# A depthwise 3x3 convolution in a gated feed-forward: eight taps on VectorE from PSUM, or five on VectorE and three on GpSimd from a padded SBUF copy

## The chip, the cores and the metric

One core of one Trainium2 chip runs the whole program. The time is the device time of one execution in microseconds. A profile is one such execution, recorded by the hardware profiler.

## The reference

Two transformer-like blocks run one after the other on 512 tokens of width 1024 (8 rows of 64 in a grid), in float32. The second block ends with a feed-forward whose gate half passes a 3x3 depthwise convolution over the grid, with zeros outside:

```python
def conv_ffn(u, w_up, conv_w, conv_b, w_down, rows, cols):
    a, g = jnp.split(u @ w_up, 2, axis=-1)
    g = grid_dwconv(g, conv_w, conv_b, rows, cols)
    return (jax.nn.silu(g) * a) @ w_down
```

The hidden width is 2816, that is 22 tiles of 128 channels. All else in the reference is the same before and after the change.

## The kernel before

Activations lie with channels on the 128 partitions and the 512 tokens in the free dimension. A matmul in float32 accuracy is made of three: each weight unit (128 output channels, 8 x 128 inputs) is split by ScalarE into a high part (`split_hi`, L472) and by VectorE into a low part (`split_lo`, L478), and TensorE adds high x high, high x low and low x high (`split_matmuls`, L489), 24 matmuls of 128x512 per unit. The split weights `wsp` have two buffers, the raw weights `wraw` four, which SyncE fills.

The up stage has 44 units, in the order gate 0, value 0, gate 1, value 1 and so on; one pair is one hidden tile. Four units, two pairs (j = 0 and 1), make one round of the loop, in PSUM banks 0 to 3. Each engine runs its own hand-written program, in order, with counting semaphores between them:

- TensorE (`pairs`, L739): per unit it waits for the low weights (`w_lo`) and then for its bank: for a gate unit until `h_cv` says that the convolution two pairs back has been read out of PSUM, for a value unit until `h_val` says the same of the product. Each finished unit adds one to `w_done`.
- ScalarE (`up_four`, L1234): after a gate unit it copies nine taps (`dert`, L1239), writes the centre tap times the gate into `cva` (L1242), splits the high part of the unit two ahead (L472), and writes the high part of the previous pair's `hid` (L1232). After a value unit it splits again, waits for `h_cv` (the taps are done) and takes the SiLU into `sl` (L1254).
- VectorE (`up_four`, L1868): after a gate unit it splits the low part of the unit two ahead (L478), adds eight taps to `cva` one after the other, each reading a shifted, cropped window of the gate in PSUM (`stt`, recorded as L1410; 441, 448 or 504 elements), and writes the low part of the previous `hid` (L1865). After a value unit it splits again and writes `hv` = value x `sl` (L1891). Between dependent operations of one engine stands a wait on its own semaphore (`own`).
- GpSimd: nothing between its share of the norm ahead of the stage (`scaled(6, ...)`) and the sums of squares in the down stage (`sums(7)`).

Then the down stage multiplies `hid` (22 tiles, high and low) by the down weights in 16 units of 33 matmuls. It waits for `hid` tiles 0 to 10 in its first unit and 11 to 21 in its second.

Other lines that are read below: L509, a multiply of a raw weight unit by a broadcast column, on VectorE and on GpSimd; L1351 and L1352, adds on GpSimd; L1297, GpSimd's running sum of squares; L1305, a product on GpSimd; L1784 (VectorE) and L1385, L1386 (GpSimd), products of spectra in an earlier stage.

Of the kernel before, what the change touches and what calls it, by code (L numbers as in the profile page):

```python
# [22 lines left out]
ALU = mybir.AluOpType  # L23
ACT = mybir.ActivationFunctionType

P = 128
D = 1024
KT = D // P
# [7 lines left out]
FT = FFN // P  # L36
NCHUNK = 6
MODU = NCHUNK * KT
GRID_W = 64
ROWS = L // GRID_W  # L40
# [77 lines left out]
def build(nc, xT, ctxT, cols, mats, w, rope, dist, posT, fw, fwout, decay, fwd, inv, out):  # L118
    def sb(name, at, shape, dt=F32):
        return nc.alloc_sbuf_tensor_at(name, shape, dt, offset=BASE + at)  # L120

    with ExitStack() as stack:
        BASE = (nc.sbuf_base + 63) // 64 * 64
        K = 1024
# [72 lines left out]
        hid = sb("hid", o_r, [P, 2, FT, L], F32R)  # L197
        sl = sb("sl", o_t, [P, 2, L])
        hv = sb("hv", o_t + 4 * K, [P, 2, L])
        cva = sb("cva", o_t + 14 * K, [P, 2, ROWS, GRID_W])  # L200

        fwdt = sb("fwdt", o_r, [P, 4, 2, 256])
        invt = sb("invt", o_r + 8 * K, [P, 4, 2, 256])
# [33 lines left out]
        def der(name, i=0, n=1):  # L237
            return dert[:, DER[name] + i:DER[name] + i + n]

        def sem(name):  # L240
            return stack.enter_context(nc.semaphore(name))
# [44 lines left out]
        g_sq, g_var, g_ln, g_h = sem("g_sq"), sem("g_var"), sem("g_ln"), sem("g_h")  # L286
        g_hi = sem("g_hi")

        h_sl, h_val, h_hi, h_lo, h_cv = sem("h_sl"), sem("h_val"), sem("h_hi"), sem("h_lo"), sem("h_cv")
        h_tp = sem("h_tp")  # L290
        h_ct = sem("h_ct")

        k_h, k_ab, k_hp, k_col, k_f, k_e, k_k = (sem("k_h"), sem("k_ab"), sem("k_hp"), sem("k_col"), sem("k_f"),
                                                 sem("k_e"), sem("k_k"))
# [15 lines left out]
        NV = 5  # L310
        NROPE = 13

        SIDE_TAPS = (3, 5, 0, 1, 2, 6, 7, 8)

        def shifted(tap):

            dy, dx = tap // 3 - 1, tap % 3 - 1
            to = (slice(max(0, -dy), ROWS - max(0, dy)), slice(max(0, -dx), GRID_W - max(0, dx)))
            of = (slice(max(0, dy), ROWS - max(0, -dy)), slice(max(0, dx), GRID_W - max(0, -dx)))
            return to, of  # L320

        PE_SUMS = (3, 5)

# [141 lines left out]
        def split_hi(act, name, i, r=None):  # L465

            o, g, n = ORD[name] + i, START[name] + i, WIDTH[name]
            k = 0 if r is None else r
            act.wait_ge(wload[g % RAW], k * 16 + 16 * (g // RAW + 1))
            if o >= 2:  # L470
                act.wait_ge(w_done, k * RAW + (o - 1))
            nc.scalar.activation(wsp[:, o % 2, 0, 0:n], wraw[:, g % RAW, 0:n], ACT.Copy).then_inc(w_hi, 1)  # L472
# [43 lines left out]
        def _(pe):  # L516
# [222 lines left out]
            def pairs(name, normed, free_a, base_a, free_b, base_b):  # L739

                def four(i, first):
                    for u in range(4):
                        pe.wait_ge(w_lo, i * 4 + (ORD[name] + u + 1))
                        if not first:
                            free, base = (free_a, base_a) if u % 2 == 0 else (free_b, base_b)
                            pe.wait_ge(free, i * 2 + (base + u // 2 - 1))
                        split_matmuls(pe, ORD[name] + u, PS[:, u, :], H, range(KT), 0, True, True,
                                      (n_h, normed) if first and u == 0 else None).then_inc(w_done, 1)
                four(0, True)  # L750
                with pe.Fori(1, FT // 2) as i:
                    four(i, False)
# [122 lines left out]
                split_matmuls(pe, ORD["hy_out"] + n, PS[:, n % 2, :], H, range(KT), 0, True, True,  # L875
                              (i_h, 0) if n == 0 else None).then_inc(w_done, 1)
            total(6)
            pairs("up", 4 * KT, h_cv, 0, h_val, FT)
            down("down", FT, n_x, 3 * KT)
            total(7)  # L880

# [2 lines left out]
        def _(act):  # L884
# [341 lines left out]
                high(6, kt, H[:, 0, kt, :], mod2_col(3, kt))  # L1226

            def up_high(i, j):

                act.wait_ge(h_val, i * 2 + (FT + j + 1))
                SC.activation(hid[:, 0, i * 2 + j, :], hv[:, j % 2, :], ACT.Copy).then_inc(h_hi, 1)  # L1232

            def up_four(i, first, last):  # L1234
                for u in range(4):
                    act.wait_ge(w_done, i * 4 + (ORD["up"] + u + 1))
                    j = u // 2
                    if u % 2 == 0:
                        SC.activation(der("taps", 9 * j, 9), colt[:, bass.ds(i * 18 + (COL["conv_w"] + 9 * j), 9)],  # L1239
                                      ACT.Copy).then_inc(h_tp, 1)  # L1240

                        SC.activation(cva[:, j, :, :].rearrange("p a b -> p (a b)"), PS[:, u, :], ACT.Copy,  # L1242
                                      scale=colt[:, bass.ds(i * 18 + (COL["conv_w"] + 9 * j + 4), 1)]).then_inc(h_ct, 1)
                    if not (last and u >= 2):
                        split_hi(act, "up", u + 2, i)
                    else:
                        split_hi(act, "down", u - 2)
                    if u % 2 == 0:
                        if not (first and u == 0):
                            up_high(i, j - 1)  # L1250
                    else:
                        act.wait_ge(h_cv, i * 2 + (j + 1))
                        act.wait_ge(h_val, i * 2 + (FT + j - 1))
                        SC.activation(sl[:, j, :], cva[:, j, :, :].rearrange("p a b -> p (a b)"), ACT.Silu,  # L1254
                                      bias=colt[:, bass.ds(i * 2 + (COL["conv_b"] + j), 1)]).then_inc(h_sl, 1)
# [26 lines left out]
        def _(pool):  # L1282
# [3 lines left out]
            def sums(k, n=L, kts=range(KT)):  # L1286

                for kt in kts:
                    q = k * KT + kt
                    pool.wait_ge(n_sq, q + 1)  # L1290
                    if kt == 0:
                        if k >= 2:
                            pool.wait_ge(n_ss, totals(k - 1))
                        PL.tensor_copy(acc_of(k), sqb[:, q % 2, 0:n]).then_inc(n_acc, 1)  # L1294
                    else:
                        pool.wait_ge(n_acc, q)
                        PL.tensor_tensor(acc_of(k), acc_of(k), sqb[:, q % 2, 0:n], ALU.add).then_inc(n_acc, 1)  # L1297

            def scaled(k, src, gain, n=L, kts=range(KT)):

                pool.wait_ge(n_rs, k + 1)
                for kt in [kt for kt in kts if kt % 4 == 3]:
                    t = k * KT + kt
                    wait_buffer(pool, t)
                    own(PL.tensor_tensor(tb[:, t % 4, 0:n], src[:, kt, 0:n], root_of(k), ALU.mult))  # L1305
                    PL.tensor_scalar(tb[:, t % 4, 0:n], tb[:, t % 4, 0:n], der(gain, kt), None,
                                     ALU.mult).then_inc(n_t[1], 1)
# [86 lines left out]
                PL.tensor_tensor(kk[:, 3, :], zpP[:, 0, :], zpP[:, 1, :], ALU.subtract).then_inc(z_w, 1)  # L1394
            sums(6)
            scaled(6, X, "a_ffn2")
            sums(7)
            pool.wait_ge(n_rs, 8)
            for kt in (3, 7):
# [5 lines left out]
        def _(dve):  # L1405
# [3 lines left out]
            def stt(o, a, s, b, op0=ALU.mult, op1=ALU.add):  # L1409
                return VE.scalar_tensor_tensor(out=o, in0=a, scalar=s, in1=b, op0=op0, op1=op1)  # L1410
# [448 lines left out]
            lows(6, 4 * KT, H, lambda kt: mod2_col(3, kt), X, "a_ffn2", range(5, KT))  # L1859

            def up_low(i, j):

                dve.wait_ge(h_hi, i * 2 + (FT + j + 1))
                VE.tensor_tensor(hid[:, 1, i * 2 + j, :], hv[:, j % 2, :], hid[:, 0, i * 2 + j, :].bitcast(F32),  # L1865
                                 ALU.subtract).then_inc(h_lo, 1)

            def up_four(i, first, last):  # L1868
                for u in range(4):
                    if not (last and u >= 2):  # L1870
                        split_lo(dve, "up", u + 2, i)
                    else:
                        split_lo(dve, "down", u - 2)
                    j = u // 2
                    if u % 2 == 0:
                        dve.wait_ge(h_tp, i * 2 + (j + 1))
                        dve.wait_ge(h_ct, i * 2 + (j + 1))
                        gate = PS[:, u, :].rearrange("p (a b) -> p a b", b=GRID_W)
                        for tap in SIDE_TAPS:
                            (ty, tx), (fy, fx) = shifted(tap)  # L1880
                            ins = stt(cva[:, j, ty, tx], gate[:, fy, fx], der("taps", 9 * j + tap), cva[:, j, ty, tx])
                            if tap != SIDE_TAPS[-1]:
                                own(ins)
                        ins.then_inc(h_cv, 1)
                        if not (first and u == 0):
                            up_low(i, j - 1)
                    else:
                        dve.wait_ge(w_done, i * 4 + (ORD["up"] + u + 1))
                        dve.wait_ge(h_sl, i * 2 + (FT + j + 1))
                        dve.wait_ge(h_lo, i * 2 + (FT + j - 1))  # L1890
                        VE.tensor_tensor(hv[:, j, :], PS[:, u, :], sl[:, j, :], ALU.mult).then_inc(h_val, 1)  # L1891
            own.enter(0, 2 * (len(SIDE_TAPS) - 1))
            up_four(0, True, False)
            with dve.Fori(1, FT // 2 - 1) as i:
                own.repeat(i)
# [156 lines left out]
```

## Time and profile before

| | us |
|---|---|
| median of three runs | 1850.58 |
| lowest and highest | 1827.86, 1852.89 |
| the profiled execution | 1852.89 |
| its span | 1851.0 |
| TensorE, VectorE, ScalarE, GpSimd busy over the span | 1676.9, 1037.1, 547.6, 453.1 |
| mean granted clock of TensorE | 0.895 |

The page gives busy time per engine, the span in 40 equal slices with tenths of busy time, and the chain of work that ended last, followed back from the last instruction. Line numbers are those of the kernel. A record's time runs from its start to its end, waits for inputs inside the operation included; records of one engine can overlap a little. PEclk is the granted TensorE clock as a share of 2.4 GHz.

### The profile page before, as it was taken

What the parts mean: (1) busy time and instruction counts of PE and PEld (TensorE: products, weight loads), DVE (VectorE), ACT (ScalarE), POOL (GpSimd) and SP (SyncE); (2) the same over time, 40 slices, a digit from 0 to 9 for tenths busy, and PEclk for the clock granted to TensorE, in tenths of its full rate; (3) what the DMA queues carried; (4) which work ended last, traced back from release to release, by engine and by line L of the source; (5) the groups of instructions that cost most, each with busy time, mean ns of one, the idle gap of its engine ahead of it and who ended that gap; (6) DMA issues with size and microseconds to landing.
All of it is one profiled execution on the core that took longest, in us unless ns stands there. A gap on an engine that the chain in (4) does not pass through costs nothing.

```text
span 1851.0 us, 18751 instructions
## 1 busy us (share of the span) xinstructions
PE 1676.9 (91%) x6630; PEld 1228.7 (66%) x6630; DVE 1037.1 (56%) x1185; ACT 547.6 (30%) x758; POOL 453.1 (24%) x318
## 2 busy tenths in 40 slices
PE   7699979999989987999999987999858799999996
PEld 6588655545544564888888842688437588888884
DVE  7724756866686426333332257466695488878322
ACT  2422331212221444222322234223104433333221
POOL 4500016775577223000001135000370300000002
PEclk9999985855585797999999988999979899999998
DMA  6211223432343221323232220232001132233321
GB/s 246 99 58 48 78 101 124 136 127 91 109 134 123 79 80 35 103 91 102 91 116 99 92 85 6 91 98 95 11 1 57 57 101 92 91 98 112 110 78 46
DMA packets 43458, 165.97 MB, mean 90 GB/s; under 512 B 4843, under 2 KB 5419, under 8 KB 42316
## 3 DMA queue, kind: packets, MB, share of 16 engines
q1 hardware_dynamic: 43404, 165.27, 27.0%
q8 instruction: 32, 0.52, 0.1%
q14 instruction: 22, 0.18, 0.0%
HBM read 163.15 MB, written 2.10 MB: 89 GB/s over the span
## 4 chain that ended last, share of the span: by engine, by line
PE 79%; DVE 10%; POOL 4%; ACT 3%; issue 2%; DMA 1%; SPq 0%; DVEq 0%; ACTq 0%; POOLq 0%
PE PS L489 57%; PE PS L668 4%; PE PS L659 4%; PE PS L640 3%; PE PS L677 3%; DVE tb L1410 1%; PE PS L649 1%; PE PS L780 1%; PE PS L866 1%; PE PS L538 1%; PE PS L564 1%; POOL acc L1297 1%; DVE H L1410 1%; POOL tb L1305 1%; DVE zpD L1784 1%
## 5 line engine op out<-in xcount | busy, mean ns | idle before, releaser
L489 PE MATMUL PS<-H,wsp 128*128 128x512 f32 x3600 | 844.3, 396 | 36.8 <-DVE H L1410 26.2
L489 PEld LDWEIGHTS PS<-H,wsp 128*128 128x128 f32 x3600 | 681.8, 190 | 195.3 <-issue 28.3
L478 DVE TENSOR_TENSOR wsp<-wraw,wsp 128x1024 fp32r<-128x1024 f32 (+1 forms) x182 | 237.3, 1305 | 527.8 <-ACT wsp L472 527.7
L472 ACT ACTIVATE wsp<-wraw 128x1024 fp32r<-128x1024 f32 (+1 forms) x182 | 202.6, 1115 | 573.0 <-PE PS L489 570.0
L489 PE MATMUL PS<-hid,wsp 128*128 128x512 f32 x1056 | 239.7, 389 | 0.0
L489 PEld LDWEIGHTS PS<-hid,wsp 128*128 128x128 f32 x1056 | 198.2, 188 | 41.2
L1294 POOL COPY acc<-sqb 128x512 f32<-128x512 f32 x5 | 5.0, 1003 | 599.9 <-ACT sqb L1274 257.7
L1410 DVE SCALAR_TENSOR_TENSOR cva<-PS,dert,cva 128x441 f32<-128x441 f32 (+2 forms) x176 | 122.3, 695 | 5.5
L1297 POOL TENSOR_TENSOR acc<-acc,sqb 128x512 f32<-128x512 f32 x35 | 57.6, 1646 | 227.8 <-ACT sqb L1274 93.3
L1036 ACT ACTIVATE Pb<-PS,smx 128x768 f32<-128x768 f32 x32 | 28.8, 901 | 274.7 <-DVE smx L1596 274.7
L659 PE MATMUL PS<-PT,V 128*64 128x128 f32 x384 | 79.7, 388 | 23.5 <-ACT PT L1043 23.5
L659 PEld LDWEIGHTS PS<-PT,V 128*64 128x64 f32 x384 | 69.6, 204 | 35.1 <-ACT PT L1043 27.3
L1343 POOL TENSOR_TENSOR strip<-ea,distt 128x896 f32<-128x896 f32 x8 | 19.5, 2443 | 271.3 <-ACT ec L1005 271.3
L668 PE MATMUL PS<-QR,KR 64*128 64x512 f32 x96 | 80.8, 934 | 0.0
L509 POOL TENSOR_TENSOR mprod<-wraw,dert 128x1024 f32<-128x1024 f32 x40 | 76.7, 1917 | 2.5
L1565 DVE TENSOR_REDUCE msum<-mprod 128x128 f32<-128x1024 f32 x40 | 76.5, 1912 | 0.3
L677 PE MATMUL PS<-pr,V 128*64 128x512 f32 x96 | 73.8, 862 | 0.0
L640 PE MATMUL PS<-KA,QA 64*128 64x256 f32 (+1 forms) x128 | 71.1, 692 | 2.9 <-ACT Pb L1036 2.3
L1591 DVE TENSOR_REDUCE mxr<-PS 128x1 f32<-128x768 f32 x32 | 30.7, 958 | 75.5 <-PE PS L640 75.4
L640 PEld LDWEIGHTS PS<-KA,QA 64*128 64x128 f32 x128 | 29.3, 252 | 63.7 <-issue 60.0
L1351 POOL TENSOR_TENSOR mprod<-mprod 128x512 f32<-128x512 f32 x40 | 61.0, 1525 | 3.1
L509 DVE TENSOR_TENSOR mprod<-wraw,dert 128x1024 f32<-128x1024 f32 x40 | 57.4, 1435 | 0.3
(243 smaller groups left out, 1713.8 us busy)
## 6 DMA issues: line engine op xcount, KB each, us to landing
wraw<-w_mod_b SPq DMA_DIRECT2D x80, 512.0 KB, 3.6
wraw<-w_ffn_in SPq DMA_DIRECT2D x44, 512.0 KB, 3.4
wraw<-w_up SPq DMA_DIRECT2D x44, 512.0 KB, 3.4
wraw<-w_hy_in SPq DMA_DIRECT2D x24, 512.0 KB, 3.5
wraw<-w_w_in SPq DMA_DIRECT2D x22, 512.0 KB, 3.5
wraw<-w_ffn_out SPq DMA_DIRECT2D x16, 704.0 KB, 4.0
wraw<-w_down SPq DMA_DIRECT2D x16, 704.0 KB, 4.0
wraw<-w_mod_a SPq DMA_DIRECT2D x16, 512.0 KB, 4.7
```

The lines of the kernel that those rows point to most:

```text
L472: nc.scalar.activation(wsp[:, o % 2, 0, 0:n], wraw[:, g % RAW, 0:n], ACT.Copy).then_inc(w_hi, 1)
L478: nc.vector.tensor_tensor(wsp[:, o % 2, 1, 0:n], wraw[:, g % RAW, 0:n], wsp[:, o % 2, 0, 0:n].bitcast(F32), ALU.subtract).then_inc(w_lo, 1)
L489: mm = nc.tensor.matmul(psum, wsp[:, o % 2, a, wk * P:(wk + 1) * P], h[:, b, kt, :], start=first and kt == kts[0] and (a, b) == (0, 0), st ...
L509: ops.tensor_tensor(mprod[:, e, :].rearrange("p (k n) -> p k n", n=P), wraw[:, g % RAW, 0:U1].rearrange("p (k n) -> p k n", n=P), dert[:, ...
L640: mm = nc.tensor.matmul(PS[:, bank, 0:b - a], QA[lo:lo + HD, t, qt * P:(qt + 1) * P], KA[lo:lo + HD, a:b], start=True, stop=True)
L659: mm = nc.tensor.matmul(PS[lo:lo + HD, 4, qt * P:(qt + 1) * P], V[:, kt, lo:lo + HD], PT[:, s % 2, kt * P:(kt + 1) * P], start=kt == 0, st ...
L668: nc.tensor.matmul(PS[:, 5, :], KR[lo:lo + HD, h // 2, kt * P:(kt + 1) * P], QR[lo:lo + HD, h // 2, :], start=True, stop=True).then_inc(r_ ...
L677: nc.tensor.matmul(PS[lo:lo + HD, 6, :], V[:, kt, P + h * HD:P + (h + 1) * HD], pr[:, r % 2, :], start=kt == 0, stop=kt == 5).then_inc(r_p ...
L1297: PL.tensor_tensor(acc_of(k), acc_of(k), sqb[:, q % 2, 0:n], ALU.add).then_inc(n_acc, 1)
L1351: own(PL.tensor_tensor(pm[:, 0:512], pm[:, 0:512], pm[:, 512:1024], ALU.add))
L1410: return VE.scalar_tensor_tensor(out=o, in0=a, scalar=s, in1=b, op0=op0, op1=op1)
L1565: VE.tensor_reduce(msum[:, m % 8, :], mprod[:, 0, :].rearrange("p (k n) -> p n k", n=P), mybir.AxisListType.X, ALU.add).then_inc(m_sum[0], 1)
```

## The change

The gate is copied by ScalarE from PSUM into a padded SBUF tile `gb` (10 x 66 for each of the two pairs of a round; its border is set to zero once by VectorE ahead of the stage), so that every tap reads a whole 8 x 64 window. VectorE adds taps 0, 1, 2, 3 and 5 into `cva`. GpSimd multiplies taps 6, 7 and 8 by their broadcast columns and adds them up in `cvb`, with `cvt` for a product on its way; VectorE then adds `cvb` to `cva`. ScalarE's weight split moves ahead of its other steps after a gate unit. TensorE's wait for a gate bank is now for `h_ct` (the centre tap was read out of PSUM) and not for the whole convolution. `h_cv` now counts one for the zeroed border and one per finished convolution.

```diff
         cva = sb("cva", o_t + 14 * K, [P, 2, ROWS, GRID_W])
+        PW = GRID_W + 2
+        gb = sb("gb", o_t + 8 * K, [P, 2, ROWS + 2, PW])
+        cvb = sb("cvb", o_t + 18 * K, [P, ROWS, GRID_W])
+        cvt = sb("cvt", COLB, [P, ROWS, GRID_W])
...
+        DVE_TAPS, POOL_TAPS = (0, 1, 2, 3, 5), (6, 7, 8)
...
-            pairs("up", 4 * KT, h_cv, 0, h_val, FT)
+            pairs("up", 4 * KT, h_ct, 0, h_val, FT)
...
+            act.wait_ge(h_cv, 1)
...
                     act.wait_ge(w_done, i * 4 + (ORD["up"] + u + 1))
-                    j = u // 2
-                    if u % 2 == 0:
-                        SC.activation(der("taps", 9 * j, 9), ...
-                        SC.activation(cva[:, j, :, :]..., PS[:, u, :], ACT.Copy, ...
                     if not (last and u >= 2):
                         split_hi(act, "up", u + 2, i)
                     else:
                         split_hi(act, "down", u - 2)
+                    j = u // 2
                     if u % 2 == 0:
+                        if not (first and u == 0):
+                            act.wait_ge(h_cv, i * 2 + j)
+                        SC.activation(gb[:, j, 1:ROWS + 1, 1:GRID_W + 1],
+                                      PS[:, u, :].rearrange("p (a b) -> p a b", b=GRID_W), ACT.Copy).then_inc(h_g, 1)
+                        SC.activation(der("taps", 9 * j, 9), ...
+                        SC.activation(cva[:, j, :, :]..., PS[:, u, :], ACT.Copy, ...
                         if not (first and u == 0):
                             up_high(i, j - 1)
                     else:
-                        act.wait_ge(h_cv, i * 2 + (j + 1))
+                        act.wait_ge(h_cv, i * 2 + (j + 2))
...
+            def up_two(i):
+                for j in range(2):
+                    pool.wait_ge(h_g, i * 2 + (j + 1))
+                    pool.wait_ge(h_tp, i * 2 + (j + 1))
+                    pool.wait_ge(h_cv, i * 2 + (j + 1))
+                    for n, tap in enumerate(POOL_TAPS):
+                        dy, dx = tap // 3, tap % 3
+                        src = gb[:, j, dy:dy + ROWS, dx:dx + GRID_W]
+                        wcol = der("taps", 9 * j + tap)
+                        own(PL.tensor_tensor((cvt if n else cvb)[:, :, :], src,
+                                             wcol.unsqueeze(2).to_broadcast([P, ROWS, GRID_W]), ALU.mult))
+                        if n:
+                            ins = PL.tensor_tensor(cvb[:, :, :], cvb[:, :, :], cvt[:, :, :], ALU.add)
+                        if 0 < n < len(POOL_TAPS) - 1:
+                            own(ins)
+                    ins.then_inc(h_cp, 1)
...
+            dve.wait_ge(n_h, 5 * KT)
+            VE.memset(gb[:, :, :, :], 0.0).then_inc(h_cv, 1)
...
                     if u % 2 == 0:
+                        dve.wait_ge(h_g, i * 2 + (j + 1))
                         dve.wait_ge(h_tp, i * 2 + (j + 1))
                         dve.wait_ge(h_ct, i * 2 + (j + 1))
-                        for tap in SIDE_TAPS:
-                            (ty, tx), (fy, fx) = shifted(tap)
-                            ins = stt(cva[:, j, ty, tx], gate[:, fy, fx], der("taps", 9 * j + tap), cva[:, j, ty, tx])
...
-                        ins.then_inc(h_cv, 1)
+                        for tap in DVE_TAPS:
+                            dy, dx = tap // 3, tap % 3
+                            own(stt(cva[:, j, :, :], gb[:, j, dy:dy + ROWS, dx:dx + GRID_W],
+                                    der("taps", 9 * j + tap), cva[:, j, :, :]))
                         if not (first and u == 0):
                             up_low(i, j - 1)
                     else:
+                        dve.wait_ge(h_cp, i * 2 + (j + 1))
+                        VE.tensor_tensor(cva[:, j, :, :], cva[:, j, :, :], cvb[:, :, :], ALU.add).then_inc(h_cv, 1)
```

## Rows read from the trace of the kernel before

**Rows 1.** The page: busy time by engine, and VectorE's row of its slices.
```profile
PE 1676.9 (91%) x6630; PEld 1228.7 (66%) x6630; DVE 1037.1 (56%) x1185; ACT 547.6 (30%) x758; POOL 453.1 (24%) x318
...
DVE  7724756866686426333332257466695488878322
```

**Rows 2.** Windows: length; busy of PE, PEld, DVE, ACT, POOL; clock, DMA share, GB/s.
```profile
1477.00:1720.00 243.00, 243.00 (x1067) 198.70 (x1066) 198.95 (x263) 90.93 (x133) 0.00 (x0) 1.00 0.30 97
...
1460.00:1480.00 20.00, 11.90 (x36) 8.65 (x37) 14.30 (x16) 9.99 (x14) 8.54 (x4) 0.69 0.12 42
```

**Rows 3.** The chain that ended last, in order of time: start, us, what.
```profile
1461.72 0.03 issue
...
1476.52 356.13 PE PS L489 x1563
...
1834.23 0.07 issue
```

**Rows 4.** The tile `hv`: ns min/median/max, first and last start in us.
```profile
L1670 DVE TENSOR_TENSOR hv<-PS,sl x22: 683/684/684, 734.2 to 963.4; 128x512 f32<-128x512 f32 x22
L1891 DVE TENSOR_TENSOR hv<-PS,sl x22: 681/684/689, 1487.3 to 1719.0; 128x512 f32<-128x512 f32 x22
```

**Rows 5.** Timeline of the stage's start and one pair: start, us, engine, idle before.
```profile
1475.71 0.75 DVE L1410 SCALAR_TENSOR_TENSOR H<-tb,dert,H 128x512 fp32r<-128x512 f32 x1 [1.12 <-ACT H L909]
...
1478.20 1.05 ACT L472 ACTIVATE wsp<-wraw 128x1024 fp32r<-128x1024 f32 x1
...
1545.05 1.23 DVE L478 TENSOR_TENSOR wsp<-wraw,wsp 128x1024 fp32r<-128x1024 f32 x1 [1.77 <-ACT wsp L472]
1546.20 5.80 DVE L1410 SCALAR_TENSOR_TENSOR cva<-PS,dert,cva 128x504 f32<-128x504 f32 x8
...
1551.92 0.68 DVE L1865 TENSOR_TENSOR hid<-hv,hid 128x512 f32 x1
1552.22 0.73 ACT L1254 ACTIVATE sl<-cva,colt 128x512 f32<-128x512 f32 x1 [2.44 <-DVE cva L1410]
1552.52 1.22 DVE L478 TENSOR_TENSOR wsp<-wraw,wsp 128x1024 fp32r<-128x1024 f32 x1
1553.65 0.68 DVE L1891 TENSOR_TENSOR hv<-PS,sl 128x512 f32<-128x512 f32 x1
1554.16 0.21 ACT L1239 ACTIVATE dert<-colt 128x9 f32 x1 [1.22 <-PE PS L489]
1554.28 0.69 ACT L1242 ACTIVATE cva<-PS,colt 128x512 f32<-128x512 f32 x1
```

**Rows 6.** GpSimd's operations by source line, and one group with its idle time.
```profile
L509 POOL TENSOR_TENSOR mprod<-wraw,dert x40: 1901/1907/2120, 275.0 to 608.8; 128x1024 f32<-128x1024 f32 x40
L1351 POOL TENSOR_TENSOR mprod<-mprod x40: 1261/1272/2299, 277.0 to 610.8; 128x512 f32<-128x512 f32 x40
L1297 POOL TENSOR_TENSOR accc<-accc,sqb x7: 723/727/1658, 54.3 to 60.5; 128x256 f32<-128x256 f32 x7
...
L1352 POOL TENSOR_TENSOR mprod<-mprod 128x256 f32<-128x256 f32 x40 | 40.3, 1007 | 3.1
```

**Rows 7.** VectorE's line 1410 with two SBUF inputs.
```profile
L1410 DVE SCALAR_TENSOR_TENSOR H<-tb,dert,H x32: 734/739/1766, 72.8 to 1475.7; 128x512 fp32r<-128x512 f32 x32
```

**Rows 8.** Timeline of VectorE and GpSimd from 1321 us.
```profile
1321.06 0.69 DVE L1784 TENSOR_TENSOR zpD<-zs,KS 128x512 f32<-128x512 f32 x1
...
1321.67 1.76 DVE L1410 SCALAR_TENSOR_TENSOR zpD<-zs,colt,KS 128x512 f32<-128x512 f32 x1
1322.84 1.71 POOL L1386 TENSOR_TENSOR zpP<-zs,KS 128x512 f32<-128x512 f32 x1
1323.35 1.75 DVE L1784 TENSOR_TENSOR zpD<-zs,KS 128x512 f32<-128x512 f32 x1
...
1325.02 1.75 DVE L1410 SCALAR_TENSOR_TENSOR zpD<-zs,colt,KS 128x512 f32<-128x512 f32 x1
```

**Rows 9.** Timeline of GpSimd from 1469 us.
```profile
1469.43 3.51 POOL L1305 TENSOR_TENSOR tb<-X,rstd 128x512 f32<-128x512 f32 x1 [4.39 <-DVE H L1410]
```

More of the change, by code:

```diff
@@ L287, in build @@
         g_hi = sem("g_hi")
-        h_sl, h_val, h_hi, h_lo, h_cv = sem("h_sl"), sem("h_val"), sem("h_hi"), sem("h_lo"), sem("h_cv")
+        h_sl, h_val, h_hi, h_lo, h_g, h_cv = (sem("h_sl"), sem("h_val"), sem("h_hi"), sem("h_lo"), sem("h_g"),
+                                              sem("h_cv"))
         h_tp = sem("h_tp")
         h_ct = sem("h_ct")
+        h_cp = sem("h_cp")
         k_h, k_ab, k_hp, k_col, k_f, k_e, k_k = (sem("k_h"), sem("k_ab"), sem("k_hp"), sem("k_col"), sem("k_f"),
@@ L311, in build @@
         NROPE = 13
[L313 to L320, printed above, removed]
+        DVE_TAPS, POOL_TAPS = (0, 1, 2, 3, 5), (6, 7, 8)
         PE_SUMS = (3, 5)
@@ L1236, in up_four @@
                     act.wait_ge(w_done, i * 4 + (ORD["up"] + u + 1))
+                    if not (last and u >= 2):
+                        split_hi(act, "up", u + 2, i)
+                    else:
+                        split_hi(act, "down", u - 2)
                     j = u // 2
                     if u % 2 == 0:
+                        if not (first and u == 0):
+                            act.wait_ge(h_cv, i * 2 + j)
+                        SC.activation(gb[:, j, 1:ROWS + 1, 1:GRID_W + 1],
+                                      PS[:, u, :].rearrange("p (a b) -> p a b", b=GRID_W), ACT.Copy).then_inc(h_g, 1)
                         SC.activation(der("taps", 9 * j, 9), colt[:, bass.ds(i * 18 + (COL["conv_w"] + 9 * j), 9)],
@@ L1243, in up_four @@
                                       scale=colt[:, bass.ds(i * 18 + (COL["conv_w"] + 9 * j + 4), 1)]).then_inc(h_ct, 1)
[L1244 to L1247, printed above, removed]
-                    if u % 2 == 0:
                         if not (first and u == 0):
@@ L1396, in _ @@
             scaled(6, X, "a_ffn2")
+            def up_two(i):
[14 more added lines that the diff above has]
+                    ins.then_inc(h_cp, 1)
+            with pool.Fori(0, FT // 2) as i:
+                own.enter(i, 4 * (len(POOL_TAPS) - 1))
+                up_two(i)
+            own.leave(FT // 2)
             sums(7)
@@ L1875, in up_four @@
                     if u % 2 == 0:
+                        dve.wait_ge(h_g, i * 2 + (j + 1))
                         dve.wait_ge(h_tp, i * 2 + (j + 1))
                         dve.wait_ge(h_ct, i * 2 + (j + 1))
-                        gate = PS[:, u, :].rearrange("p (a b) -> p a b", b=GRID_W)
-                        for tap in SIDE_TAPS:
-                            (ty, tx), (fy, fx) = shifted(tap)
-                            ins = stt(cva[:, j, ty, tx], gate[:, fy, fx], der("taps", 9 * j + tap), cva[:, j, ty, tx])
-                            if tap != SIDE_TAPS[-1]:
-                                own(ins)
-                        ins.then_inc(h_cv, 1)
+                        for tap in DVE_TAPS:
+                            dy, dx = tap // 3, tap % 3
+                            own(stt(cva[:, j, :, :], gb[:, j, dy:dy + ROWS, dx:dx + GRID_W],
+                                    der("taps", 9 * j + tap), cva[:, j, :, :]))
                         if not (first and u == 0):
@@ L1891, in up_four @@
                         VE.tensor_tensor(hv[:, j, :], PS[:, u, :], sl[:, j, :], ALU.mult).then_inc(h_val, 1)
-            own.enter(0, 2 * (len(SIDE_TAPS) - 1))
+            own.enter(0, 2 * len(DVE_TAPS))
             up_four(0, True, False)
```

## The prediction

> **What bounds the kernel now.** I read the page's busy shares and slices first [rows 1]: TensorE is the busy engine (91%), and in the slices from 1481 us on VectorE stands at 7 and 8 tenths. The chain that ended last [rows 3] says the same: from 1476.52 it lies for 356 us on one matmul line, and nothing of the convolution is on it. So work taken off VectorE here can give almost nothing. The up stage does 22 pairs (gate unit, value unit); the products `hv` start 22 times from 1487.3 to 1719.0 [rows 4], 231.7/21 = 11.03 us a pair. The same matmuls in the first block's stage, whose VectorE is mostly free, start their `hv` from 734.2 to 963.4 [rows 4], 10.91 us a pair. That 0.12 us a pair, 2.6 us in all, is all that a lighter VectorE could give back in this stage.
>
> One pair in order of time [rows 5]: VectorE runs the gate-side split (from 1545.05), eight taps (from 1546.20, 5.80 us), the `hid` low part, the value-side split (from 1552.52) and the `hv` product (ends at 1554.33), 9.3 of 11 us. The value-side split is 1.22 us long and ends at 1553.74, some 0.4 us before ScalarE is released by the next finished gate unit (1554.16), so little slack is left for that split before; behind it the next split waits 1.77 us for ScalarE.
>
> **What the change removes.** Three of eight taps leave VectorE and the five that stay read `gb` in SBUF over all 512 elements. Before, a tap cost 5.80/8 = 0.725 us with `cva` and PSUM as inputs. The nearest rows for two SBUF inputs are the modulation's, 0.74 us in the record [rows 7]. So alone, five taps are 3.7 us and the added sum (as the other 512-wide tensor ops, 0.68) brings them to 4.4, against 5.8. TensorE waits for `h_ct` instead of `h_cv` before reusing a gate bank; it did not stand for that wait before, so nothing is won.
>
> **What it adds in front.** The fill of `gb` (1,320 elements) follows VectorE's last H tile and holds up ScalarE's first steps of the stage. Bound from below nothing, from above 1320/1024 of a 1.22 us split, 1.6 us. ScalarE's first split came at 1478.20, behind two small activations that now come behind it [rows 5]; H ended at 1476.46, so the fill is over by 1478.1, and the cost is nothing. Without this cover it would be 1.6 us. ScalarE gains one 0.69 us copy per pair, 22 x 0.69 = 15 us on an engine that is busy 91 of 243; it is in the loop below. There are no new DMAs, and SyncE's queue passes nothing.
>
> **What it adds on GpSimd.** Per pair three multiplies by a broadcast column and two adds, chained. An undisturbed add of 512 is 1.26 us [rows 6]; of 256, 0.72 us; that is 0.19 us fixed and 0.54 us for 256 more elements. The multiply by a broadcast column has a row at 1,024 elements, median 1.91 us [rows 6]; with the same fixed part, 512 cost 0.19 + 1.72/2 = 1.05 us. Bounds: half of the row, 0.95, and the add's 1.26. I take 1.05, as it is the same operation. Together 3 x 1.05 + 2 x 1.26 = 5.7 us, and four own waits at 0.08 (3.1 us idle over 40, [rows 6]): 6.0 us.
>
> **What they do to each other.** This decides. At 1321 us both engines run 512-wide ops with two SBUF inputs each [rows 8]: the first VectorE op takes 0.69 us, the next ones 1.75, against 0.68 to 0.75 alone, and GpSimd's take 1.71 against 1.26. Starts on VectorE step by 1.67 to 1.68 us. They take turns, and one turn of each costs 1.67 us. Before, the taps had only one SBUF input and GpSimd was silent, so this kernel never paid it in this stage. Now taps, sum, low part and both splits all have two. The Trainium skill, "SBUF — State Buffer", section "SBUF: two separate sides", says that a VectorE op with two SBUF inputs and a GpSimd op that reads SBUF exclude each other, for the whole instruction. The turns agree on exclusion; by whole instructions a turn would be 0.74 + 1.26 = 2.00 us, and by the row it is 1.67. I use the row, and the larger number is a rival below.
>
> **The loop that sets the new pace**, from the end of one gate-side split to that of the next pair:
> - five turns. Those with an add 1.67; those with a multiply 0.21 less (1.26 - 1.05), 1.46: 3 x 1.46 + 2 x 1.67 = 7.72 us. GpSimd's first multiply can start when the split ends, since ScalarE's gate copy and taps (0.69 + 0.21) fall under it; the first tap waits for it.
> - low part 0.68, value-side split 1.22 and the sum 0.69, all on VectorE: 2.59. The GpSimd part is done by then; VectorE is the one that is late.
> - SiLU on ScalarE 0.73, then ScalarE's next weight split 1.05, which is queued behind the SiLU: 1.78. The `hv` product (0.68) lies under the latter.
> - the gate-side split 1.22.
> - five handoffs between engines. The chain's own, from ScalarE's `rstd` to VectorE and from its square to GpSimd, are 0.03 and 0.07 us [rows 3]; at 0.05: 0.25.
>
> Sum 7.72 + 2.59 + 1.78 + 1.22 + 0.25 = 13.56 us against 11.03: 2.53 a pair. TensorE then waits for the value unit's weights, whose split stands behind all five taps. The first pair starts as before, so 21 extended pairs: 53 us. At the end the first unit of the down stage (33 matmuls) covers the last pair's `hv` and `hid`; its second unit waits for a split behind the last taps, and I add 1 us. The profiled execution is 1852.9 us (span 1851.0 and 1.9 around it), 2.3 above the median 1850.6: 1852.9 + 54 = **1907 us**.
>
> Within this case, multiplies at 0.95 take 0.3 off the loop (1901), at 1.26 add 0.6 (1920). If turns with multiplies were also 0.2 shorter, 12.7 a pair: 1888. Its own range is 1890 to 1925.
>
> **Rivals.**
> *A, no slower (chance 0.12).* The engines do not disturb each other much, because waits between taps leave GpSimd room. Then GpSimd's chain is the longest loop: 6.0 + sum 0.68 + SiLU 0.73 + split 1.05 + copy 0.69 + taps 0.21 + handoffs 0.25 = 9.6 us, below TensorE's 10.91: 1850 to 1853 us. It decides if the loop stays under 11.03, that is if five turns cost less than 5.2 us, 1.04 a turn. For it: before, only 9.3 us of VectorE's pair were used. Against it: the turns of 1.67 [rows 8], and all work with two SBUF inputs summed, turns 7.72, low part 0.68, two splits 2.44 and sum 0.69, which is 11.5 us.
>
> *B, much slower (chance 0.2).* Either each holds the inputs for its whole record: five turns are 5 x 0.74 + 3 x 1.05 + 2 x 1.26 = 9.4, the loop 15.2. Or VectorE's queued ops keep GpSimd out: at 1469.43 one GpSimd product took 3.51 us, over 2 us more than alone [rows 9]. If taps, low part and split (3.7 + 0.68 + 1.22) all pass after one multiply, four GpSimd ops (4.6 and 0.3 of waits) follow bare: 1.05 + 5.6 + 4.9 + 0.69 + 1.78 + 1.22 + 0.25 = 15.5. In both, 4.2 to 4.5 more a pair: 1941 to 1947 us. Against it: each tap waits for the one before, which gives GpSimd an opening at each, as in [rows 8].
>
> *C, TensorE's clock falls (chance 0.1).* It would stand idle about 2.5 us a pair. Where it was idle for a good part of a stretch (1460 to 1480: busy 11.9 of 20) the mean clock was 0.69 [rows 2], a mix of the two levels 1.2 and 2.4 GHz. The conv loop leaves TensorE's units some room, since each pair needs 10.91 of 13.56. Only under a mean of 0.80 does it decide; at 0.75 a pair is 10.91/0.75 = 14.5, and the time 1852.9 + 21 x 3.5 = 1927 us.
>
> The forecast itself has 0.5; the remaining 0.08 lie on both sides of it. The range **1880 to 1945** leaves out A, and the upper edge of B. This kernel's measurement can tell about 2% from no change, 37 us, so 1888 is the bound: slower is forecast, B, C and most of the rest, 0.84; within 2% is A and the forecast's lower edge, 0.15; faster by over 2% 0.01, since TensorE is full and 2.6 us is all there is.
>
> **What would show each step.** In the new profile the 22 `hv` starts should be 13.6 us apart; VectorE's tap records 1.4 to 1.8 us instead of 0.74 (rival A: near 0.74); GpSimd's ops 1.4 to 1.8, not 1.05 and 1.26 (one of over 3 us speaks for B); TensorE should wait some 2.5 us a pair for VectorE's value-side split; ScalarE's SiLU should wait for VectorE's sum, and that sum not for GpSimd (if it does, B). The first split of the stage should start near 1478.2; the 110 us of the down stage should not change. The prediction is wrong if tap records are undisturbed, or if turns are far from 1.5 us.

## The result, and the profile after

| | before | after |
|---|---|---|
| median, us | 1851.7 | 1901.0 |
| lowest to highest | 1827.9 to 1856.0 | 1881.9 to 1910.2 |
| ratio, 95% interval | | 1.029, 1.022 to 1.037 |
| span of the profiled execution | 1851.0 | 1889.4 |
| starts of the up stage's `hv`, first to last | 1487.3 to 1719.0 | 1474.3 to 1758.8 |
| us per pair (that over 21) | 11.03 | 13.55 |

The ratio is over fast executions alone, and one further execution of the changed kernel, in a slow state at 3959 us, is in none of these figures.

The kernel is slower by 49 us in the medians; 1907 was forecast, in a range of 1880 to 1945. The spread within each kernel is some 28 us, and a good part of it lies outside the changed code. The tile `hv` shows this, since its first line belongs to the first block, which is the same in both kernels. Columns: ns min/median/max, first and last start in us.

```profile
L1696 DVE TENSOR_TENSOR hv<-PS,sl x22: 681/684/685, 717.3 to 946.5; 128x512 f32<-128x512 f32 x22
L1920 DVE TENSOR_TENSOR hv<-PS,sl x22: 691/692/693, 1474.3 to 1758.8; 128x512 f32<-128x512 f32 x22
```

Against [rows 4] the first block's `hv` starts 17 us earlier (717.3 for 734.2) and the up stage's 13 us earlier. In the other runs below this start lies between 717 and 735 us as well. So the up stage is compared by its own pace, from first to last `hv`: 284.5 us against 231.7, 52.8 more. From VectorE's last H tile (1476.46 before, 1459.94 after) to the end of the span it is 374.5 against 429.5, 55 us more; 54 were worked out.

The stage in windows, to be read beside [rows 2]: busy us and counts of PE, PEld, DVE, ACT, POOL, then the clock.

```profile
1474.00:1759.00 285.00, 246.84 (x1021) 196.45 (x1020) 251.42 (x211) 93.50 (x148) 156.47 (x105) 0.96 0.25 81
```

TensorE was busy all of its 243 us and is now busy 247 of 285. VectorE is busy 251 us instead of 199, although it has three taps fewer. The tiles `cva`, `gb` and `cvb` show why (columns as above):

```profile
L1436 DVE SCALAR_TENSOR_TENSOR cva<-gb,dert,cva x110: 1412/1420/1668, 1463.8 to 1753.4; 128x512 f32<-128x512 f32 x110
L1412 POOL TENSOR_TENSOR cvt<-gb,dert x44: 1369/1374/1378, 1464.8 to 1751.5; 128x512 f32<-128x512 f32 x44
L1412 POOL TENSOR_TENSOR cvb<-gb,dert x22: 1437/1448/1856, 1463.3 to 1746.4; 128x512 f32<-128x512 f32 x22
L1415 POOL TENSOR_TENSOR cvb<-cvb,cvt x44: 1612/1619/1626, 1466.2 to 1752.9; 128x512 f32<-128x512 f32 x44
```

No single tap of the 110 was undisturbed: the shortest took 1.41 us, where such an operation alone takes 0.74 [rows 7]. GpSimd's adds took 1.62 where 1.26 is the undisturbed time [rows 6]. One pair in order of time, to be read beside [rows 5] (start, us, engine, idle before and its releaser):

```profile
1597.39 1.44 POOL L1412 TENSOR_TENSOR cvb<-gb,dert 128x512 f32<-128x512 f32 x1 [5.69 <-ACT dert L1248]
1597.96 7.72 DVE L1436 SCALAR_TENSOR_TENSOR cva<-gb,dert,cva 128x512 f32<-128x512 f32 x5
1598.91 1.37 POOL L1412 TENSOR_TENSOR cvt<-gb,dert 128x512 f32<-128x512 f32 x1
1600.36 1.61 POOL L1415 TENSOR_TENSOR cvb<-cvb,cvt 128x512 f32<-128x512 f32 x1
...
1602.05 1.38 POOL L1412 TENSOR_TENSOR cvt<-gb,dert 128x512 f32<-128x512 f32 x1
...
1606.02 0.69 DVE L1894 TENSOR_TENSOR hid<-hv,hid 128x512 f32 x1 [0.34 <-DVE cva L1436]
1606.63 1.22 DVE L477 TENSOR_TENSOR wsp<-wraw,wsp 128x1024 fp32r<-128x1024 f32 x1
1607.77 0.68 DVE L1916 TENSOR_TENSOR cva<-cva,cvb 128x512 f32<-128x512 f32 x1
...
1608.66 0.72 ACT L1258 ACTIVATE sl<-cva,colt 128x512 f32<-128x512 f32 x1 [5.76 <-DVE cva L1916]
1609.29 1.05 ACT L471 ACTIVATE wsp<-wraw 128x1024 fp32r<-128x1024 f32 x1
1609.51 0.69 DVE L1920 TENSOR_TENSOR hv<-PS,sl 128x512 f32<-128x512 f32 x1 [1.06 <-ACT sl L1258]
...
1610.37 1.23 DVE L477 TENSOR_TENSOR wsp<-wraw,wsp 128x1024 fp32r<-128x1024 f32 x1 [0.17 <-ACT wsp L471]
```

Five taps take 7.72 us, more than the eight of before (5.80). GpSimd's starts step by 1.45 us after a multiply (1598.91 to 1600.36) and by 1.69 us after an add (1600.36 to 1602.05): one operation of each engine per step. The sum at 1607.77 waits for nothing; GpSimd had finished at 1605.1. TensorE's wait is for the split that stands behind all five taps. The waits of TensorE from 1488 to 1760 us (us in total, times, longest us), of which 1.0 us, once, belongs to the down stage:

```profile
PE PS L488 <- DVE wsp L477: 36.1, 20, 2.4
```

### The profile page after: what moved, and what is told of

Its sections match the earlier page's. It is cut to its first block and busy times, and to the rows that moved or that the text cites. A ratio compares the mean times of both kernels' runs of the same rounds, so it can differ in the third digit from the quotient of the medians.

```text
span 1889.4 us, 18991 instructions
## 1 busy us (share of the span) xinstructions
PE 1666.4 (88%) x6630; PEld 1220.6 (65%) x6630; DVE 1104.0 (58%) x1142; ACT 555.6 (29%) x780; POOL 621.0 (33%) x428
## 5 line engine op out<-in xcount | busy, mean ns | idle before, releaser
L488 PE MATMUL PS<-H,wsp 128*128 128x512 f32 x3600 | 859.5, 400 | 77.3 <-DVE wsp L477 45.1
L1436 DVE SCALAR_TENSOR_TENSOR cva<-gb,dert,cva 128x512 f32<-128x512 f32 x110 | 166.8, 1517 | 3.8
L658 PE MATMUL PS<-PT,V 128*64 128x128 f32 x384 | 74.4, 369 | 25.8 <-ACT PT L1042 25.8
L658 PEld LDWEIGHTS PS<-PT,V 128*64 128x64 f32 x384 | 64.7, 193 | 37.9 <-ACT PT L1042 31.4
L667 PE MATMUL PS<-QR,KR 64*128 64x512 f32 x96 | 75.0, 870 | 0.1
L1412 POOL TENSOR_TENSOR cvb<-gb,dert 128x512 f32<-128x512 f32 x22 | 32.2, 1465 | 125.3 <-ACT dert L1248 125.3
L1415 POOL TENSOR_TENSOR cvb<-cvb,cvt 128x512 f32<-128x512 f32 x44 | 71.2, 1619 | 3.4
L1389 POOL TENSOR_TENSOR zpP<-zs,KS 128x512 f32<-128x512 f32 x8 | 12.6, 1581 | 173.2 <-DVE zs L1802 172.8
L639 PE MATMUL PS<-KA,QA 64*128 64x256 f32 (+1 forms) x128 | 64.9, 638 | 2.9 <-ACT Pb L1035 2.3
```

Source lines behind the costliest of these rows:

```text
L488: mm = nc.tensor.matmul(psum, wsp[:, o % 2, a, wk * P:(wk + 1) * P], h[:, b, kt, :], start=first and kt == kts[0] and (a, b) == (0, 0), st ...
L639: mm = nc.tensor.matmul(PS[:, bank, 0:b - a], QA[lo:lo + HD, t, qt * P:(qt + 1) * P], KA[lo:lo + HD, a:b], start=True, stop=True)
L658: mm = nc.tensor.matmul(PS[lo:lo + HD, 4, qt * P:(qt + 1) * P], V[:, kt, lo:lo + HD], PT[:, s % 2, kt * P:(kt + 1) * P], start=kt == 0, st ...
L667: nc.tensor.matmul(PS[:, 5, :], KR[lo:lo + HD, h // 2, kt * P:(kt + 1) * P], QR[lo:lo + HD, h // 2, :], start=True, stop=True).then_inc(r_ ...
L1415: ins = PL.tensor_tensor(cvb[:, :, :], cvb[:, :, :], cvt[:, :, :], ALU.add)
```

## The experiments

Two theories stood against each other at first. *Turns*: VectorE's operations with two SBUF inputs and GpSimd's take turns, and a loop of VectorE's work, the SiLU and a weight split sets the pace. *Waits*: the engines hardly disturb each other, and VectorE stands waiting for GpSimd's partial sum. Two further suspects are that a tap read from the padded SBUF copy is slow in itself, and that the new order on ScalarE costs. Each experiment is read by its pace, the starts of `hv` over 21, in one profile. Times of whole runs stand beside it, but most are single ones, and the kernel before, run again on the same occasions, took anything from 1825 to 1856 us: they tell little by themselves. A *turn* below is the time from one GpSimd operation's start to the next one's while VectorE runs its taps.

| | us per pair | profiled or single run, us |
|---|---|---|
| before | 11.03 | 1852.9 |
| the changed kernel | 13.55 | span 1889.4 |
| no partial sum on VectorE | 11.68 | 1872.6 |
| eight taps on VectorE from SBUF, no GpSimd | 10.99 | 1853.6 |
| five taps from PSUM, three on GpSimd | 11.06 | 1840.3 |
| before, with ScalarE's new order | 10.96 | 1839.6 |
| GpSimd's operations half as large | 11.17 | 1843.6 |
| gate split ahead of the SiLU and `hv` | 12.18 | 1867.0 |
| GpSimd fills instead of multiplies | 10.94 | 1851.4 |
| six taps on VectorE, two on GpSimd | 12.76 | 1891.2 |

**Without the partial sum on VectorE.** The last tap signals that the convolution is done; two waits keep `gb` and `cvb` free of overwriting.

```diff
-                            own(stt(cva[:, j, :, :], gb[...], der("taps", 9 * j + tap), cva[:, j, :, :]))
+                            ins = stt(cva[:, j, :, :], gb[...], der("taps", 9 * j + tap), cva[:, j, :, :])
+                            if tap != DVE_TAPS[-1]:
+                                own(ins)
+                        ins.then_inc(h_cv, 1)
...
-                        dve.wait_ge(h_cp, i * 2 + (j + 1))
-                        VE.tensor_tensor(cva[:, j, :, :], cva[:, j, :, :], cvb[:, :, :], ALU.add).then_inc(h_cv, 1)
```

> The changed kernel, but VectorE neither waits for GpSimd's partial sum nor adds it (taps 6 to 8 are left out of the result; GpSimd still computes them). Turns theory (each VectorE op with two SBUF inputs and each GpSimd op take turns): tap records stay near 1.5 us in the mean and GpSimd's near 1.37 and 1.62; the loop loses the sum (0.69) and the SiLU and ScalarE's split, which now lie beside VectorE's work: 7.7 + 0.7 + 1.2 + 0.7 + 1.2 = 11.5 to 11.8 us between hv starts (13.55 in the changed kernel), stage about 37 us shorter. Wait theory (what costs is VectorE waiting for a late partial sum, ops undisturbed): taps near 0.75 us and 11.0 us a pair.

```profile
L1439 DVE SCALAR_TENSOR_TENSOR cva<-gb,dert,cva x110: 1412/1421/1677, 1485.0 to 1735.2; 128x512 f32<-128x512 f32 x110
L1924 DVE TENSOR_TENSOR hv<-PS,sl x22: 676/679/681, 1493.7 to 1738.9; 128x512 f32<-128x512 f32 x22
```

These are rows of the tiles `cva` and `hv` of that run. 11.68 us a pair, and the taps are as long as in the changed kernel (1.42) with nobody waiting for GpSimd. The theory of waits falls. The pace is 1.87 us shorter, about what the loop loses: the sum (0.68), and VectorE's idle times for the SiLU and for ScalarE's split (1.06 and 0.17 in the pair above), since these no longer stand between VectorE's steps.

**All eight taps on VectorE from the padded copy.**

```diff
-        DVE_TAPS, POOL_TAPS = (0, 1, 2, 3, 5), (6, 7, 8)
+        DVE_TAPS, POOL_TAPS = (0, 1, 2, 3, 5, 6, 7, 8), ()
...
-            with pool.Fori(0, FT // 2) as i:
-                own.enter(i, 4 * (len(POOL_TAPS) - 1))
-                up_two(i)
-            own.leave(FT // 2)
```

(and the sum is gone and the last tap signals, as above)

> The changed kernel with all eight taps on VectorE from the padded SBUF copy, GpSimd idle, no sum. Turns theory: taps fall to 0.75 us each although they read SBUF, 6.2 us for eight, and the pair is TensorE-bound again: 10.9 to 11.0 us between hv starts, so 0 +- 3 us against the kernel before. Slow-source theory (taps from a padded SBUF window are slow in themselves): taps stay at 1.4 us or so, eight of them 11 to 12 us, and over 15 us a pair, +90 us.

```profile
L1432 DVE SCALAR_TENSOR_TENSOR cva<-gb,dert,cva x176: 746/752/755, 1480.9 to 1716.1; 128x512 f32<-128x512 f32 x176
```

The same operation on the same data takes 0.752 us when GpSimd is silent, and the pair 10.99. The source in SBUF is not slow, and eight such taps fit under TensorE.

**Five taps from PSUM.** VectorE's taps read the gate in PSUM with cropped windows as before and have one SBUF input; GpSimd's share and the sum stay.

```diff
-                            own(stt(cva[:, j, :, :], gb[:, j, dy:dy + ROWS, dx:dx + GRID_W],
-                                    der("taps", 9 * j + tap), cva[:, j, :, :]))
+                            (ty, tx), (fy, fx) = shifted(tap)
+                            own(stt(cva[:, j, ty, tx], gate[:, fy, fx], der("taps", 9 * j + tap), cva[:, j, ty, tx]))
...
-            pairs("up", 4 * KT, h_ct, 0, h_val, FT)
+            pairs("up", 4 * KT, h_cv, 1, h_val, FT)
```

> The changed kernel, but VectorE's five taps read PSUM in cropped windows as before (one SBUF input each); GpSimd's three taps and the sum stay; TensorE waits for the finished convolution again. Turns theory: taps back to 0.73 us, GpSimd's ops at 1.05 and 1.26 beside them and longer only beside the low part and the splits; GpSimd's chain of 6 to 8 us fits, 10.9 to 11.4 us between hv starts, 1850 to 1860 us. Wait theory: the chain through GpSimd is as long as in the changed kernel, about 13.5 us a pair and 1905 us.

Over ten runs its ratio to the kernel before is 1.004, 1.000 to 1.009: the loss is gone, with all of GpSimd's work in place. Tiles `cva` and `cvt`, the tile `hid`'s low part, and one value-side split from the timeline:

```profile
L1443 DVE SCALAR_TENSOR_TENSOR cva<-PS,dert,cva x110: 672/684/745, 1467.5 to 1701.7; 128x441 f32<-128x441 f32 x44, 128x504 f32<-128x504 f32 x44, 128x448 f32<-128x448 f32 x22
L1419 POOL TENSOR_TENSOR cvt<-gb,dert x44: 1042/1045/1048, 1468.5 to 1702.3; 128x512 f32<-128x512 f32 x44
L1422 POOL TENSOR_TENSOR cvb<-cvb,cvt x44: 1292/1458/2144, 1469.6 to 1703.4; 128x512 f32<-128x512 f32 x44
L1901 DVE TENSOR_TENSOR hid<-hv,hid x22: 693/1216/1468, 1481.8 to 1709.4; 128x512 f32 x18, 128x512 fp32r<-128x512 f32 x4
...
1582.10 2.31 DVE L484 TENSOR_TENSOR wsp<-wraw,wsp 128x1024 fp32r<-128x1024 f32 x1
```

Beside taps with one SBUF input the multiplies run at 1.045 us, undisturbed (1.05 was worked out), and the taps at 0.68 to 0.74. The turns have moved to where two SBUF inputs are left: the low part takes 1.22 in the median instead of 0.68, the value-side split 2.31 instead of 1.22, and some adds up to 2.1. So VectorE still pays some 1.6 us a pair for GpSimd's work; it costs no time because TensorE stays busy throughout (200.0 of the 200 us from 1500 to 1700).

**ScalarE's new order alone**, put into the kernel before:

```diff
+                    if not (last and u >= 2):
+                        split_hi(act, "up", u + 2, i)
+                    else:
+                        split_hi(act, "down", u - 2)
                     j = u // 2
                     if u % 2 == 0:
                         SC.activation(der("taps", 9 * j, 9), ...
```

(the same four lines behind the centre tap are taken out)

> The kernel before with one part of the change alone: ScalarE's weight split ahead of the tap copy and the centre tap. Turns theory: no loop changes, 10.9 to 11.0 us between hv starts; at most the 0.12 us a pair above the first block's 10.91 is won. If the new order on ScalarE were to blame for part of the loss: over 11.1 us a pair.

10.96 us a pair: harmless, and over 22 pairs 1.5 us better than before, too little for the times of whole runs to show.

**GpSimd's operations at half size.**

```diff
-                        src = gb[:, j, dy:dy + ROWS, dx:dx + GRID_W]
+                        src = gb[:, j, dy:dy + ROWS // 2, dx:dx + GRID_W]
...
-                            ins = PL.tensor_tensor(cvb[:, :, :], cvb[:, :, :], cvt[:, :, :], ALU.add)
+                            ins = PL.tensor_tensor(cvb[:, 0:ROWS // 2, :], cvb[:, 0:ROWS // 2, :], cvt[:, 0:ROWS // 2, :], ALU.add)
```

> The changed kernel, but GpSimd's five operations per pair cover 256 elements instead of 512 (taps 6 to 8 act on rows 0 to 3 of the grid alone; cvb is zeroed once for the rest). The profile of the changed kernel has turns of 1.46 (multiply) and 1.70 us (add). Turns theory: a turn shrinks by what half the GpSimd operation saves alone, 0.43 and 0.54, to 1.03 and 1.16; five cost 5.4 instead of 7.7 and the pair 11.2 to 11.3 us. If each engine held the input for its whole record: five turns 5 x 0.75 + 3 x 0.62 + 2 x 0.72 = 7.1, the pair 12.9. If a collision had a fixed price whatever the size: 13.5.

Its timeline, with the same columns as that of the pair above:

```profile
1590.13 5.33 DVE L1436 SCALAR_TENSOR_TENSOR cva<-gb,dert,cva 128x512 f32<-128x512 f32 x5
1590.65 0.94 POOL L1412 TENSOR_TENSOR cvt<-gb,dert 128x256 f32<-128x256 f32 x1
1591.67 1.07 POOL L1415 TENSOR_TENSOR cvb<-cvb,cvt 128x256 f32<-128x256 f32 x1
1592.82 0.94 POOL L1412 TENSOR_TENSOR cvt<-gb,dert 128x256 f32<-128x256 f32 x1
```

Turns are now 1.02 and 1.15 us, where 1.03 and 1.16 were expected; five taps cost 5.33 and the pair 11.17. A multiply's turn is longer than a bare tap (0.75) by 0.70 us at full size and by 0.27 at half, an add's by 0.94 and 0.40. So the price of a collision depends on the other engine's operation and shrinks with its size; in all four cases it is that operation's own time less some 0.35 us (for the half multiply its own time is the 0.62 estimated above). Neither a fixed price nor a hold for the whole record fits.

**The next gate unit's split ahead of the SiLU and `hv`.** On ScalarE it goes to where the engine waits for the sum; on VectorE it follows the sum:

```diff
                         VE.tensor_tensor(cva[:, j, :, :], cva[:, j, :, :], cvb[:, :, :], ALU.add).then_inc(h_cv, 1)
+                        if not (last and u == 3):
+                            if last:
+                                split_lo(dve, "down", 0)
+                            else:
+                                split_lo(dve, "up", u + 3, i)
```

(`split_hi` in the same way ahead of ScalarE's wait for `h_cv`; the splits after gate units fall away but for the first)

> The changed kernel, with the next gate unit's weight split moved forward on both engines: ScalarE does it before the SiLU (it waits for the sum there anyway), VectorE right behind the sum and before the hv product, so that the SiLU lies beside VectorE's split. Loop theory (the pair is VectorE's own work plus SiLU and ScalarE's split): the idle time ahead of hv (1.0) and ahead of the gate-side split (0.2) goes, 12.3 to 12.5 us a pair, some 23 us less than the changed kernel, about 1878 us; GpSimd's and VectorE's records in the turns unchanged. If GpSimd's chain or TensorE were the loop: no change, 13.5 us.

```profile
1598.69 0.68 DVE L1923 TENSOR_TENSOR cva<-cva,cvb 128x512 f32<-128x512 f32 x1
...
1599.30 1.22 DVE L477 TENSOR_TENSOR wsp<-wraw,wsp 128x1024 fp32r<-128x1024 f32 x1
1599.59 0.72 ACT L1264 ACTIVATE sl<-cva,colt 128x512 f32<-128x512 f32 x1 [0.65 <-DVE cva L1923]
...
1600.43 0.69 DVE L1932 TENSOR_TENSOR hv<-PS,sl 128x512 f32<-128x512 f32 x1
...
1601.60 2.46 DVE L1442 SCALAR_TENSOR_TENSOR cva<-gb,dert,cva 128x512 f32<-128x512 f32 x2 [0.48 <-ACT cva L1257]
```

In this timeline the two idle times of 1.06 and 0.17 us are gone and VectorE works without a break from the sum to `hv`; a new wait of 0.48 for the centre tap stands ahead of the taps. 12.18 us a pair, a little better than the 12.3 to 12.5 expected; the first multiply now runs ahead of the first tap undisturbed. The ratio to the kernel before is 1.019 (1.011 to 1.027) over six runs, median 1879. So the idle times were part of the loop, as worked out, and it can be shortened, but what is left is VectorE's own work with the turns in it, and that is still over TensorE's 10.9.

**Fills on GpSimd.** Same count, same tiles, but nothing is read.

```diff
-                        own(PL.tensor_tensor((cvt if n else cvb)[:, :, :], src,
-                                             wcol.unsqueeze(2).to_broadcast([P, ROWS, GRID_W]), ALU.mult))
+                        own(PL.memset((cvt if n else cvb)[:, :, :], 0.0))
                         if n:
-                            ins = PL.tensor_tensor(cvb[:, :, :], cvb[:, :, :], cvt[:, :, :], ALU.add)
+                            ins = PL.memset(cvb[:, :, :], 0.0)
```

> The changed kernel, but GpSimd's five operations per pair are fills of the same 512-element tiles (they write and read nothing; taps 6 to 8 are left out of the result), in an unrolled loop. VectorE's five taps, its wait and its sum stay. If only GpSimd operations that read SBUF take turns with VectorE's two-input ones: taps at 0.75 us, 10.9 to 11.0 us a pair. If GpSimd's writes count too: taps longer than 0.75 by about the length of a fill, and a pair over 11.2 us.

```profile
L1433 DVE SCALAR_TENSOR_TENSOR cva<-gb,dert,cva x110: 749/752/755, 1479.3 to 1711.2; 128x512 f32<-128x512 f32 x110
...
L1414 POOL MEMSET cvb<- x44: 524/527/529, 1479.9 to 1709.5; 128x512 f32 x44
```

Every one of the 110 taps is undisturbed (maximum 0.755) beside fills of 0.53 us. So the collision comes with GpSimd's reading SBUF, not with its being active or writing.

**Two taps on GpSimd instead of three.**

```diff
-        DVE_TAPS, POOL_TAPS = (0, 1, 2, 3, 5), (6, 7, 8)
+        DVE_TAPS, POOL_TAPS = (0, 1, 2, 3, 5, 6), (7, 8)
```

> The changed kernel with tap 6 back on VectorE: six taps there from the padded copy, two on GpSimd (two multiplies, one add). Turns theory: three of six taps take a turn, 2 x 1.46 + 1.70 + 3 x 0.78 = 7.0 us instead of 7.7, so the pair 12.8 us although VectorE has one tap more to do: 15 us less than the changed kernel. If VectorE's number of taps set the pace: more than 13.55 us a pair.

```profile
1594.38 6.93 DVE L1436 SCALAR_TENSOR_TENSOR cva<-gb,dert,cva 128x512 f32<-128x512 f32 x6
```

The timeline has six taps in 6.93 us where five took 7.72, and the pair is 12.76 us. A tap given to GpSimd costs VectorE more (two turns, 0.7 and 0.9 us longer than bare taps) than doing it (0.78).

## Why the prediction was right, and where it missed

- **TensorE is the bound before, nothing is to be gained.** Right. The versions whose VectorE is undisturbed (fills, new order, eight taps) come to 10.94 to 10.99 us a pair against 11.03; the floor from the first block is 10.91.
- **The price of GpSimd's operations.** The multiply was put at 1.05 and is 1.045 alone; the add at 1.26, and 1.29 is the shortest beside PSUM taps.
- **The turns.** Forecast 1.46 and 1.67, measured 1.45 and 1.69; five of them 7.72 us in both. This was the term that decided the sign, and it came from one stretch of the kernel before where both engines happened to run such operations [rows 8]. Five experiments bear on it: the turns stay without the wait, vanish without GpSimd, without the second SBUF input and without GpSimd's reads, and shrink with its operations' size.
- **The loop.** Forecast 13.56, measured 13.55. In the pair shown: low part, split and sum 2.77 with a gap of 0.34 ahead of them (forecast 2.59 without it), SiLU and split 1.68 (forecast 1.78; the records overlap a little), the gate-side split 1.23 (1.22), handoffs 0.27 (0.25). The total of this pair, 13.67, is a little over the mean; in the pair before it the gap is 0.18 and the wait ahead of `hv` 0.89 instead of 1.06. The forecast had that gap at nothing and took no overlap off the records, so that small errors of opposite sign stand in the sum: that it fits to 0.01 us is partly luck.
- **The fill of `gb`** took 1.16 us, inside the bounds of 0 and 1.6, and ScalarE's first split came 1.5 us after the last H tile against 1.7 before: hidden, as forecast.
- **The first pair and the end: missed.** The prediction let the first pair start as before. But the turns stand in it too: its first `hv` comes 14.3 us after the last H tile instead of 10.8, 3.5 us more, for which the sum had nothing. At the end 1 us was added for the down stage's second unit. TensorE waits 1.0 us there, but ahead of the last `hv`, and from that `hv` to the end of the span it is 130.6 us instead of 132.0, 1.4 less. So the 55 us measured are 3.5 + 52.8 - 1.4, and the 54 forecast were 0 + 53 + 1: the total fits better than its parts.
- **What TensorE does in the gap: missed in part.** It was to wait some 2.5 us a pair. It waited 1.8 us (35.0 us in 19 waits, without that of the down stage). Some of the rest went into a lower clock, which the sum had left out: in the windows of 20 us from 1480 on, the mean clock is 0.91 in six of the first eight, and TensorE is idle there for 1.6 us a pair. From 1640 to 1740, at clock 1.00, it is idle for 2.2 us a pair; the last 0.3 stay unexplained. So rival C's lower clock did occur in small. It cost no time, since the pace is the same in both stretches (two pairs take 27.1 us throughout). That the waits brought the clock down is not shown: TensorE was idle longest where the clock was full.
- **Rival A** (no conflict) is refuted by the shortest tap, 1.41 us, **rival B** in both forms: no GpSimd operation passed 1.86 us, and half-size operations gave 11.17 us and not 12.9. The Trainium skill, "SBUF — State Buffer", section "SBUF: two separate sides", states that a VectorE operation with two SBUF inputs contends with a GpSimd operation that reads SBUF and not with one that only writes it, and that whichever starts first gets the pair of ports that they share for the whole instruction. In which operations meet, the runs agree (taps of 0.752 us beside fills, 1.42 beside reads). In the length they do not: by whole instructions, taken as the records, a turn with a multiply would be 0.75 + 1.05 = 1.80 us and one with an add 2.04; measured are 1.45 and 1.69. If the two exclude each other, some 0.35 us of the two records lies outside that time.

The medians differ by 49 us where 53 to 55 are seen in the stage. That is within the spread of the code ahead of the stage and isn't evidence of a gain elsewhere.

## What to carry to other kernels

Before moving work from VectorE to GpSimd, count how many SBUF inputs VectorE's operations at that time have: with two, each operation of 512 elements that read SBUF on GpSimd cost VectorE its own time less 0.35 us here, 0.70 for a multiply and 0.94 for an add. The three taps would have taken VectorE 2.3 us; given to GpSimd they cost it 4.0 us in turns and 0.7 for the sum. With one input in PSUM the taps ran undisturbed beside GpSimd. The same three taps then cost no time, as the turns that were left at the low part and the split fitted under TensorE, where they lost 2.5 us a pair when VectorE read a tidier copy in SBUF. And look first whether the engine that is to be relieved is on the chain at all: here it had slack, and the best that any version could bring was 0.1 us a pair.

## What the runs showed that had not been expected

A GpSimd fill of 128x512 float32 takes 0.53 us and leaves VectorE's two-input operations at 0.752 us, so writing alone doesn't collide. The turns are steady (adds 1.612 to 1.626 us over 44), so one row of a collision was enough to price 110 of them.
